# Buffers for gathered keys and values in the sample attention of a decoder step: keys 1 to 2, values 2 to 1, given free in halves

## The chip, the cores and the metric

One core of a Trainium2 (trn2) chip runs the whole program. The metric is the device time of one execution in microseconds (us); smaller is better. TensorE's clock has two levels, 1.2 and 2.4 GHz; the profile gives the granted share of the higher one.

## The reference, cut to what matters

One step of a decoder layer for 256 prompt tokens and 8 sample sequences of 8 new tokens each, model width 1024, all float32. Forgetting attention ("fox") and block-sparse attention ("moba") have 8 heads of 64 each. Each sample sequence attends to 1024 cached positions, which lie in 8 pages of 128 rows that a page table scatters over the cache.

```python
past_k = cache_k[page_table].reshape(DB, -1, H, Dh)
past_v = cache_v[page_table].reshape(DB, -1, H, Dh)
k_all = jnp.concatenate([past_k, k], axis=1)
v_all = jnp.concatenate([past_v, v], axis=1)
out = fox_attend(q, k_all, v_all, F[..., past_len:], F, q_pos, k_pos)
```

The moba heads do the same with another score bias, and drop the worst of four blocks of 256 positions. The two outputs are normalised, go through one output projection and then through a mixture of 32 experts (top 2 of a group), and a final norm.

For one sequence the keys of both groups are 2 x 1024 x 512 x 4 bytes = 4.2 MB, and its values as much.

## The kernel before, in words

The instruction streams of the engines are written by hand, one function each, and synchronised by counting semaphores. SBUF's large part is `ring`, three slots of 32 KB a partition (`slot[0]` to `slot[2]`, line 155). The first 190 us load the modulation and projection weights through these slots (SP's queue), project, and do the prompt's attention. The part after 408 us is the output projection (L1808), routing, and the experts, whose weights SP's queue streams through the same memory (L436 on).

Between them is the sample attention, one sequence `p` after the other (`NB` = 8). TensorE's order of work is the loop at L1785. For each `p` it

- turns the keys of sequence `p + 1` (`turn_keys`, L1700): 16 tiles, each four 128x128 transposes (L1712) into one of four PSUM banks. ScalarE empties the even tiles (L760) and VectorE the odd ones (L1178), into SBUF; a tile may only begin when the tile four before it is out of its bank (L1710). Each tile raises `kt_tp` by one;
- turns the output of `p - 1` (`turn_output`, L1768) and scores sequence `p + 1` (`pair_scores`, L1715 to L1734);
- turns the probabilities of `p` (`turn_pair`, L1742), and multiplies them by the values (`pair_values`): 64 matmuls of L1755 over the cached values, the first 32 for the rows `q` = 0 and the others for `q` = 1, and 8 of L1760 for the tokens' own values. The last one raises `v_done`.

VectorE works out the score maxima (L1189 to L1199), ScalarE the exponentials (L766), and VectorE scales the output (L1212).

The cached rows come by indirect transfers issued on POOL (`load_rows`, L546): one gather (L550) brings 128 rows of 8 KB, 1 MB, for one group `g` and one half `q`. So a sequence takes four gathers for its keys and four for its values. One function issues them all in program order:

```python
load_keys(0)
load_values(0)
load_values(1)
...
load_keys(1)
for p in range(2, NB):
    load_keys(p)
    load_values(p)
```

Keys live in `slot[0]`. `load_keys(p)` waits until the first 8 tiles of sequence `p - 1` are turned, issues the two gathers of fox, waits for the other 8, and issues those of moba. Values alternate between `slot[1]` and `slot[2]`; `load_values(p)` waits until all of `pair_values(p - 2)` is done and issues four gathers. So in the steady state POOL issues four gathers of values at the start of a turn, two of keys right behind them, and two of keys at the turn's end. On TensorE, `turn_keys` waits for `k_in` of its group, and `pair_values` for `v_in` of its buffer (L1747) before the first matmul.

SP's queue loads the output projection's weights (`w_out`, 4.2 MB, L433) into `slot[0]` once `kt_tp` tells that all keys are turned, and the first two experts' weights (L441 to L443) once the last `v_done` is in.

Of the kernel before, what the change touches and what calls it, by code (L numbers as in the profile page):

```python
# [27 lines left out]
P = 128  # L28
# [3 lines left out]
NB = 8  # L32
# [93 lines left out]
def trunk_kernel(nc, ins, outs):  # L126
# [5 lines left out]
    cache_k, cache_v = [cache_fox_k, cache_moba_k], [cache_fox_v, cache_moba_v]  # L132
# [9 lines left out]
    with ExitStack() as ctx:  # L142
# [3 lines left out]
        def sem(name):  # L146
            return ctx.enter_context(nc.semaphore(name))
# [7 lines left out]
        slot = [ring[:, i * SLOT:(i + 1) * SLOT] for i in range(RS)]  # L155
# [40 lines left out]
        v_row = sb("v_row", [P, 2 * NB], I32)  # L196

        def region(a, n):
# [120 lines left out]
        ps = [ctx.enter_context(nc.psum_tensor(f"ps{i}", [P, 512], F32)) for i in range(8)]  # L319
# [3 lines left out]
        k_in = [sem(f"k_in{g}") for g in range(2)]  # L323
        v_in = [sem(f"v_in{i}") for i in range(2)]
# [14 lines left out]
            lg_ready sel_rdy rank_mm tabs slot h_out h_in0 h_in1 htok_tp htok_ev g2_tp g2_ev gt_mm gt_ev sort_tp  # L339
# [58 lines left out]
        def _(sp):  # L398
# [33 lines left out]
            sp.wait_ge(S["kt_tp"], 16 * NB)  # L432
# [8 lines left out]
            sp.wait_ge(S["v_done"], NB)  # L441
# [51 lines left out]
        def _(pool):  # L493
# [52 lines left out]
            def load_rows(cache, dst, p, inc):  # L546

                rows = cache[0].rearrange("r (l t) h d -> (r l) (t h d)", t=4)
                for q in range(2):
                    pool.indirect_dma_start(dst[:, 2048 * q:2048 * q + 2048], None, rows,  # L550
                                            bass.IndirectOffsetOnAxis(v_row[:, 2 * p + q:2 * p + q + 1], 0)
                                            ).then_inc(inc, 16)

            def load_keys(p):
                for g in range(2):
                    if p == 0:
                        pool.wait_ge(ring_free[0], 4)
                    else:
                        pool.wait_ge(S["kt_tp"], 16 * (p - 1) + 8 * (g + 1))
                    load_rows(cache_k[g], slot[0][:, 4096 * g:4096 * g + 4096], p, k_in[g])  # L560

            def load_values(p):
                if p < 2:
                    pool.wait_ge(ring_free[1 + p], 3 - p)
                else:
                    pool.wait_ge(S["v_done"], p - 1)
                for g in range(2):
                    load_rows(cache_v[g], slot[1 + p % 2][:, 4096 * g:4096 * g + 4096], p, v_in[p % 2])

            pool.wait_ge(S["v_row"], 4)  # L570
            load_keys(0)
            load_values(0)
            load_values(1)
            pool.wait_ge(S["out_moba"], 16 * 6)
            nc.gpsimd.memset(q_blk[:, 1], 0.0).then_inc(S["q_zero"], 1)
            load_keys(1)
            for p in range(2, NB):
                load_keys(p)
                load_values(p)
# [48 lines left out]
        def _(act):  # L628
# [274 lines left out]
            act.wait_ge(S["g2_tp"], 1)  # L903
            for hf in range(2):
                nc.scalar.copy(g2_row[:, 512 * hf:512 * hf + 512], ps[6 + hf][0:NSEQ, :]).then_inc(S["g2_ev"], 1)
            for r in range(6):
                act.wait_ge(S["gt_mm"], r + 1)
                t, hf = r // 2, r % 2
                n = TILES[t][1]
                nc.scalar.copy(g_tok[0:n, t, 512 * hf:512 * hf + 512], ps[r][0:n, :]).then_inc(S["gt_ev"], 1)  # L910
# [32 lines left out]
        def _(v):  # L943
# [264 lines left out]
            def pair_scaled(p):  # L1208
                v.wait_ge(S["v_done"], p + 1)
                if p:  # L1210
                    v.wait_ge(S["o_tp"], p)
                ts(o_nat, ps[3][:, 0:2 * P], inv1, None, ALU.mult).then_inc(S["o_set"], 1)  # L1212
# [250 lines left out]
        def _(pe):  # L1463
# [236 lines left out]
            def turn_keys(p):  # L1700
                for g in range(2):
                    pe.wait_ge(k_in[g], 16 * 2 * (p + 1))
                    kd = slot[0][:, 4096 * g:4096 * g + 4096].rearrange("p (q t n) -> p q t n", q=2, t=4)
                    for k in range(8):
                        c, q = k // 2, k % 2
                        j = 8 * g + k
                        if j == 1 and 2 <= p < 4:
                            pe.wait_ge(S["var_done"], p)
                        if j >= 4:
                            pe.wait_ge(S["kt_v" if j % 2 else "kt_a"], 8 * p + (j - 4) // 2 + 1)  # L1710
                        for t in range(4):
                            last = tp(ps[4 + k % 4][:, t * P:(t + 1) * P], kd[:, q, t, c * P:(c + 1) * P], ident)  # L1712
                        last.then_inc(S["kt_tp"], 1)
# [32 lines left out]
            def pair_values(p):  # L1746
                pe.wait_ge(v_in[p % 2], 64 * (p // 2 + 1))  # L1747
                if p:
                    pe.wait_ge(S["o_done"], 4 * p)
                vv = slot[1 + p % 2].rearrange("p (g q t n) -> p q t g n", g=2, q=2, t=4)  # L1750
                for q in range(2):
                    pe.wait_ge(S["p_ev"], 3 * p + q + 1)
                    for t in range(4):
                        for c in range(PC):
                            mm(ps[3][32 * c:32 * c + 32, 0:2 * P].rearrange("p (g n) -> p g n", g=2),  # L1755
                               p_turn[:, q, t, 32 * c:32 * c + 32], vv[:, q, t, :, c * P:(c + 1) * P],
                               start=(q == 0 and t == 0), stop=False)
                pe.wait_ge(S["p_ev"], 3 * p + 3)
# [199 lines left out]
            last.then_inc(S["g2_tp"], 1)  # L1958
# [33 lines left out]
```

## Time and profile before

| | us |
|---|---|
| median of 3 runs | 771.01 (770.86 to 772.52) |
| the profiled execution | 774.0 |
| its span on the core | 772.1 |
| mean granted TensorE clock | 0.926 of 2.4 GHz |
| TensorE busy (matmul) | 629.3, 82% of the span |
| VectorE, ScalarE, POOL busy | 306.2, 189.6, 144.1 |
| moved by DMA | 233.2 MB, mean 302 GB/s |

The rows further down come from that profiled execution. A row of the timeline gives start and duration in us, the engine, the line, the operation, the tensors (out<-in), a count, and in brackets how long the engine was idle before it and what ended the wait. PE is TensorE's matmul side, PEld its weight loads, DVE VectorE, ACT ScalarE, POOL GpSimd, SPq the queue of SyncE. A row of windows gives for a stretch its length, busy time (and count) of PE, PEld, DVE, ACT and POOL, the granted clock, the DMA engines' busy share, and GB/s. Ends of matmuls are modelled. Releasers are inferred.

### The profile page before, as it was taken

The page shows a single profiled execution, that of the slowest core. Times are in us where ns is not written, and L with a number is a line of the kernel's source. Part 1 is how long each engine was busy: PE and PEld are TensorE (multiplying, and loading weights), DVE is VectorE, ACT ScalarE, POOL GpSimd, SP SyncE. Part 2 cuts the span into 40 slices and gives each one's busy share as a digit, 9 for nine tenths or more (in the row PEclk, how much of TensorE's full clock was granted, in tenths as well). Part 3 has the DMA queues.
Part 4 walks back from the last instruction along what each step waited for, and adds up shares of the span by engine and source line. Part 5 has one row for each costly group of instructions (what it writes and reads, how often), then busy time and mean ns, then how long its engine had stood idle before and what let it go on. Part 6 is the DMA issues. An engine that isn't in the chain of part 4 may idle for free.

```text
span 772.1 us, 11399 instructions
## 1 busy us (share of the span) xinstructions
PE 629.3 (82%) x4436; PEld 385.0 (50%) x4436; DVE 306.2 (40%) x778; ACT 189.6 (25%) x485; POOL 144.1 (19%) x179
## 2 busy tenths in 40 slices
PE   4789999997878998888999992498888687778770
PEld 2355546653565665565658791354444343434320
DVE  2411311212965454665543267234443333242307
ACT  1202000101854344333341142111111111111133
POOL 3020300211012222332200002012222211222130
PEclk9979999999999999989999996699999999999965
DMA  9998768973416689987988059579799999999442
GB/s 315 409 362 301 254 249 309 359 299 121 186 53 252 239 350 409 371 346 306 368 361 325 2 209 408 204 274 418 306 416 417 417 416 417 416 417 416 170 143 74
DMA packets 48607, 233.23 MB, mean 302 GB/s; under 512 B 6452, under 2 KB 6637, under 8 KB 32052
## 3 DMA queue, kind: packets, MB, share of 16 engines
q1 hardware_dynamic: 30242, 145.80, 47.3%
q0 software_dynamic: 15344, 79.96, 27.1%
q10 hardware_dynamic: 2978, 6.88, 2.5%
q8 instruction: 29, 0.48, 0.2%
q14 instruction: 14, 0.11, 0.0%
HBM read 220.51 MB, written 17.87 MB: 309 GB/s over the span
## 4 chain that ended last, share of the span: by engine, by line
PE 59%; DMA 21%; DVE 10%; ACT 4%; issue 2%; ACTq 1%; SPq 1%; POOL 1%; another core or an unknown queue 1%; POOLq 0%; DVEq 0%
DMA ring<-w 12%; PE ps L1887 11%; PE ps L1605 9%; PE ps L1712 7%; PE ps L1808 5%; DMA ring<-w_in 4%; PE ps L1609 4%; PE ps L1732 4%; PE ps L1755 3%; DVE work L1399 2%; PE ps L1723 2%; PE ps L1504 2%; PE ps L1896 2%; DMA ring<-w_ada 2%; PE ps L1964 1%
## 5 line engine op out<-in xcount | busy, mean ns | idle before, releaser
L1887 PE MATMUL ps<-ring,work 128*64 128x256 f32 x960 | 121.8, 412 | 19.0 <-DMA ring<-w 15.9
L1887 PEld LDWEIGHTS ps<-ring,work 128*64 128x64 f32 x960 | 74.8, 147 | 57.7 <-issue 29.1
L1712 PE MATMUL ps<-cst,ring 128*128 128x128 f32 x512 | 68.9, 292 | 14.8 <-DVE work L1178 9.9
L1605 PE MATMUL ps<-xh,ring 128*128 128x320 f32 x256 | 73.1, 445 | 7.1 <-DMA ring<-w_in 7.1
L1399 DVE TENSOR_SCALAR work<-work 128x128 f32<-128x128 f32 x32 | 15.7, 491 | 145.0 <-ACT work L850 145.0
L1712 PEld LDWEIGHTS ps<-cst,ring 128*128 128x128 f32 x512 | 60.3, 149 | 24.6 <-DVE work L1178 13.0
L1605 PEld LDWEIGHTS ps<-xh,ring 128*128 128x128 f32 x256 | 49.4, 196 | 29.1 <-DMA ring<-w_in 7.3
L1178 DVE COPY work<-ps 128x512 f32<-128x512 f32 x64 | 43.6, 691 | 37.3 <-PE ps L1712 35.6
L1896 PE MATMUL ps<-ring,work 128*64 128x512 f32 x240 | 56.8, 593 | 0.7 <-ACT work L854 0.7
L602 POOL DMA_INDIRECT scr_y<-work,y_row x32 | 31.5, 984 | 113.4 <-DVE work L1410 104.4
L760 ACT COPY work<-ps 128x512 f32<-128x512 f32 x64 | 36.6, 591 | 48.5 <-PE ps L1712 44.0
L850 ACT ACTIVATE work<-ps 128x128 f32<-128x128 f32 x32 | 8.9, 278 | 138.9 <-PE ps L1887 138.9
L1609 PE MATMUL ps<-ring,xh 128*128 128x512 f32 (+1 forms) x96 | 42.4, 594 | 0.0
L1808 PE MATMUL ps<-xh,ring 128*128 128x256 f32 (+2 forms) x192 | 38.6, 362 | 0.0
L1029 DVE TENSOR_SCALAR work<-ps 128x320 f32<-128x320 f32 (+2 forms) x11 | 6.0, 545 | 81.2 <-PE ps L1605 54.5
L596 POOL COPY work<-work 128x512 f32 x32 | 19.6, 612 | 94.4 <-PE ps L1887 74.7
L1808 PEld LDWEIGHTS ps<-xh,ring 128*128 128x128 f32 x192 | 31.6, 191 | 6.7
L550 POOL DMA_INDIRECT ring<-cache_fox_k,v_row x16 | 15.1, 947 | 99.0 <-PE ps L1504 60.3
L550 POOL DMA_INDIRECT ring<-cache_fox_v,v_row x16 | 15.0, 938 | 98.1 <-PE ps L1760 64.7
L1399 DVE RECIPROCAL work<-work 128x128 f32<-128x128 f32 x32 | 30.5, 953 | 1.1
L661 ACT ACTIVATE work<-ps 128x320 f32<-128x320 f32 (+2 forms) x11 | 5.3, 481 | 104.4 <-PE ps L1605 71.8
L1755 PE MATMUL ps<-ring,work 128*32 128x256 f32 x512 | 29.3, 380 | 1.8 <-ACT work L776 1.8
(372 smaller groups left out, 842.4 us busy)
## 6 DMA issues: line engine op xcount, KB each, us to landing
ring<-w SPq DMA_DIRECT2D x90, 1024.0 KB
ring<-w_ada SPq DMA_DIRECT2D x4, 4096.0 KB, 14.1
ring<-w_ada SPq DMA_DIRECT2D x4, 2048.0 KB, 16.0
ring<-w_in SPq DMA_DIRECT2D x2, 4096.0 KB, 34.2
ring<-w_in SPq DMA_DIRECT2D x2, 2048.0 KB
ring<-w_out SPq DMA_DIRECT2D x1, 4096.0 KB, 17.3
work<-w SPq DMA_DIRECT2D x3, 1024.0 KB, 8.3
scr_y<-work POOLq DMA_DIRECT2D x1, 2304.0 KB, 15.4
```

The source lines that it names most:

```text
L602: pool.indirect_dma_start(y_halves, bass.IndirectOffsetOnAxis(y_row[:, e:e + 1], 0), y_st[:, e % 2, :], None, bounds_check=2 * ASSIGN - 1, ...
L760: nc.scalar.copy(dst, src).then_inc(S["kt_a"], 1)
L1178: nc.vector.tensor_copy(dst, src).then_inc(S["kt_v"], 1)
L1399: steps = [lambda: ts(s, s, 1.0, None, ALU.add), lambda: nc.vector.reciprocal(s, s), lambda: tt(s, s, a, ALU.mult), lambda: tt(hid[:, par, ...
L1605: last = mm(ps[r % 4][:, 0:NT], wv[:, k, col:col + P], hT[:, k, :], start=(k == 0), stop=(k == KC - 1))
L1609: last = mm(ps[r % 4][0:n, :], hT[:, k, t0:t0 + n], wv[:, k, col:col + W], start=(k == 0), stop=(k == KC - 1))
L1712: last = tp(ps[4 + k % 4][:, t * P:(t + 1) * P], kd[:, q, t, c * P:(c + 1) * P], ident)
L1732: last = mm(ps[q][32 * c:32 * c + 32, :], q_blk[:, g, p, c, :], kt[g][:, c, 512 * q:512 * q + 512], start=False, stop=(g == 1))
L1755: mm(ps[3][32 * c:32 * c + 32, 0:2 * P].rearrange("p (g n) -> p g n", g=2), p_turn[:, q, t, 32 * c:32 * c + 32], vv[:, q, t, :, c * P:(c + ...
L1808: last = mm(ps[OUT_BANK[r]][:, 0:t1 - t0], wv[:, k, m * P:(m + 1) * P], oT[:, k, t0:t1], start=(k == 0), stop=(k == KC - 1))
L1887: last = mm(o, h_cur[:, par, c, :], w[:, c, f], start=(c == 0), stop=(c == KC - 1))
L1896: last = mm(ps[2 + par][BLK * hf:BLK * hf + BLK, :], hid_t[:, par, f, :], w2_rows[k][f][:, 512 * hf:512 * hf + 512], start=(f == 0), stop= ...
```

## The change

Keys get two buffers, `slot[0]` and `slot[1]`, alternating by sequence, each with its own semaphores. Values get one, `slot[2]`, whose halves `q` = 0 and `q` = 1 have a semaphore each; `pair_values` raises `v_done` after the first half too, so it counts two a sequence, and waits for each half just before its matmuls. POOL issues the gathers in another order: keys of 0 and 1, values of 0, then keys of 2, and in the loop keys of `p + 2` ahead of values of `p`. `w_out` goes to `slot[0]` once seven sequences' keys are turned. One semaphore, `g2_tp`, is merged into `gt_mm` in the gate rows at the end.

```diff
-            sp.wait_ge(S["kt_tp"], 16 * NB)
+            sp.wait_ge(S["kt_tp"], 16 * (NB - 1))
...
-            sp.wait_ge(S["v_done"], NB)
+            sp.wait_ge(S["v_done"], 2 * NB)
...
             def load_keys(p):
                 for g in range(2):
+                    if p < 2:
+                        pool.wait_ge(ring_free[p], 4 - p)
+                    else:
+                        pool.wait_ge(S["kt_tp"], 16 * (p - 2) + 8 * (g + 1))
+                    for q in range(2):
+                        load_rows(cache_k[g], slot[p % 2][:, 4096 * g:4096 * g + 4096], p, q, k_in[g][p % 2])
+
+            def load_values(p):
+                for q in range(2):
                     if p == 0:
-                        pool.wait_ge(ring_free[0], 4)
+                        pool.wait_ge(ring_free[2], 2)
                     else:
-                        pool.wait_ge(S["kt_tp"], 16 * (p - 1) + 8 * (g + 1))
-                    load_rows(cache_k[g], slot[0][:, 4096 * g:4096 * g + 4096], p, k_in[g])
-
-            def load_values(p):
-                if p < 2:
-                    pool.wait_ge(ring_free[1 + p], 3 - p)
-                else:
-                    pool.wait_ge(S["v_done"], p - 1)
-                for g in range(2):
-                    load_rows(cache_v[g], slot[1 + p % 2][:, 4096 * g:4096 * g + 4096], p, v_in[p % 2])
+                        pool.wait_ge(S["v_done"], 2 * (p - 1) + q + 1)
+                    for g in range(2):
+                        load_rows(cache_v[g], slot[2][:, 4096 * g:4096 * g + 4096], p, q, v_in[q])

             pool.wait_ge(S["v_row"], 4)
             load_keys(0)
+            load_keys(1)
             load_values(0)
-            load_values(1)
             pool.wait_ge(S["out_moba"], 16 * 6)
             nc.gpsimd.memset(q_blk[:, 1], 0.0).then_inc(S["q_zero"], 1)
-            load_keys(1)
-            for p in range(2, NB):
-                load_keys(p)
+            load_keys(2)
+            for p in range(1, NB):
+                if p + 2 < NB:
+                    load_keys(p + 2)
                 load_values(p)
...
             def turn_keys(p):
                 for g in range(2):
-                    pe.wait_ge(k_in[g], 16 * 2 * (p + 1))
-                    kd = slot[0][:, 4096 * g:4096 * g + 4096].rearrange("p (q t n) -> p q t n", q=2, t=4)
+                    pe.wait_ge(k_in[g][p % 2], 16 * 2 * (p // 2 + 1))
+                    kd = slot[p % 2][:, 4096 * g:4096 * g + 4096].rearrange("p (q t n) -> p q t n", q=2, t=4)
...
             def pair_values(p):
-                pe.wait_ge(v_in[p % 2], 64 * (p // 2 + 1))
                 if p:
                     pe.wait_ge(S["o_done"], 4 * p)
-                vv = slot[1 + p % 2].rearrange("p (g q t n) -> p q t g n", g=2, q=2, t=4)
+                vv = slot[2].rearrange("p (g q t n) -> p q t g n", g=2, q=2, t=4)
                 for q in range(2):
+                    pe.wait_ge(v_in[q], 32 * (p + 1))
                     pe.wait_ge(S["p_ev"], 3 * p + q + 1)
                     for t in range(4):
                         for c in range(PC):
-                            mm(ps[3][32 * c:32 * c + 32, 0:2 * P].rearrange("p (g n) -> p g n", g=2),
+                            last = mm(ps[3][32 * c:32 * c + 32, 0:2 * P].rearrange("p (g n) -> p g n", g=2),
                                p_turn[:, q, t, 32 * c:32 * c + 32], vv[:, q, t, :, c * P:(c + 1) * P],
                                start=(q == 0 and t == 0), stop=False)
+                    if q == 0:
+                        last.then_inc(S["v_done"], 1)
...
             pe.wait_ge(S["hid_t"], NE)
             for k in range(KC):
                 last = tp(ps[6 + k // 4][0:NSEQ, k % 4 * P:(k % 4 + 1) * P], gate2[:, k, :], ident)
-            last.then_inc(S["g2_tp"], 1)
+            last.then_inc(S["gt_mm"], 1)
```

## Rows read from the trace of the kernel before

**Rows 1.** The chain that ended last, 220 to 412 us, shares by line

```profile
by line: PE ps L1712 29.6%; PE ps L1732 14.3%; PE ps L1755 13.3%; PE ps L1723 8.6%; DVE work L1178 4.0%; ACT work L760 3.0%; another core or an unknown queue 2.3%; ACT work L776 2.2%; PE ps L1760 2.1%; PE ps L1742 2.1%; PE ps L1774 2.0%; AC
```

**Rows 2.** Waits, 220 to 410 us: us in total, times, longest

```profile
PEld ps L1712 <- DVE work L1178: 13.0, 13, 3.1
...
PEld ps L1712 <- DMA ring<-cache_fox_k,v_row: 0.8, 1, 0.8
```

**Rows 3.** Windows of six of the eight turns (columns as told above)

```profile
221.30:230.12 8.82, 8.82 (x67) 8.82 (x67) 5.00 (x8) 4.52 (x8) 1.88 (x2) 0.81 0.16 44
...
262.17:272.41 10.24, 8.02 (x67) 7.07 (x67) 5.23 (x8) 4.87 (x10) 5.64 (x6) 1.00 0.78 290
...
308.51:319.96 11.45, 9.43 (x66) 8.15 (x67) 5.23 (x8) 5.58 (x14) 5.63 (x6) 0.86 0.88 333
...
332.17:343.57 11.40, 9.12 (x65) 7.92 (x66) 5.23 (x8) 5.63 (x15) 5.63 (x6) 0.87 0.83 323
...
357.51:367.77 10.26, 8.03 (x67) 7.08 (x67) 5.23 (x8) 5.59 (x14) 5.64 (x6) 1.00 0.77 309
...
379.79:388.37 8.58, 7.63 (x66) 7.10 (x67) 5.23 (x8) 5.41 (x14) 3.75 (x4) 1.00 0.81 284
```

**Rows 4.** Timeline, 286 to 296 us (start, duration, engine, line, idle before)

```profile
286.15 5.02 PE L1712 MATMUL ps<-cst,ring 128*128 128x128 f32 x44
...
286.52 0.94 POOL L550 DMA_INDIRECT ring<-cache_fox_v,v_row  x1 [11.66 <-PE ps L1760]
...
289.46 0.59 ACT L760 COPY work<-ps 128x512 f32<-128x512 f32 x1 [0.29 <-PE ps L1712]
...
290.76 0.69 DVE L1178 COPY work<-ps 128x512 f32<-128x512 f32 x1 [1.04 <-PE ps L1712]
...
292.18 0.59 ACT L760 COPY work<-ps 128x512 f32<-128x512 f32 x1 [2.13 <-PE ps L1712]
...
293.60 0.69 DVE L1178 COPY work<-ps 128x512 f32<-128x512 f32 x1 [2.15 <-PE ps L1712]
...
295.07 1.29 DVE L1178 COPY work<-ps 128x512 f32<-128x512 f32 x2 [0.78 <-PE ps L1712]
```

**Rows 5.** Timeline of POOL, 226 to 229 us

```profile
226.89 0.95 POOL L550 DMA_INDIRECT ring<-cache_fox_k,v_row  x1 [22.87 <-PE ps L1712]
...
228.14 0.94 POOL L550 DMA_INDIRECT ring<-cache_fox_k,v_row  x1 [0.30 <-issue]
```

**Rows 6.** Windows: rates of the transfers, GB/s in the last column

```profile
226.89:229.00 2.11, 2.11 (x22) 2.11 (x21) 1.75 (x3) 1.34 (x3) 1.80 (x2) 1.00 0.23 39
...
229.00:240.00 11.00, 9.68 (x87) 5.43 (x84) 4.88 (x13) 3.35 (x7) 1.96 (x3) 1.00 0.94 372
...
289.00:295.00 6.00, 4.13 (x33) 3.23 (x31) 2.08 (x3) 1.93 (x4) 3.76 (x4) 1.00 0.95 366
...
396.00:398.00 2.00, 1.83 (x36) 1.39 (x40) 1.90 (x7) 0.66 (x3) 0.00 (x0) 1.00 1.02 420
```

**Rows 7.** Timeline, 386 to 404 us

```profile
388.39 0.37 SPq L433 DMA_DIRECT2D ring<-w_out  x1
...
396.17 3.66 PE L1755 MATMUL ps<-ring,work 128*32 128x256 f32 x64 [0.22 <-ACT work L776]
...
403.06 3.66 PE L1755 MATMUL ps<-ring,work 128*32 128x256 f32 x64 [0.22 <-ACT work L776]
```

**Rows 8.** The chain in order of time (start, us, what)

```profile
320.88 1.91 PE ps L1723 x4
...
344.93 3.21 PE ps L1723 x4
...
406.72 0.61 PE ps L1760 x8
...
585.41 5.38 PE ps L1887 x32
...
593.64 3.62 PE ps L1887 x32
```

More of the change, by code:

```diff
@@ L322, in trunk_kernel @@
         ring_in = [sem(f"ring_in{i}") for i in range(RS)]
-        k_in = [sem(f"k_in{g}") for g in range(2)]
-        v_in = [sem(f"v_in{i}") for i in range(2)]
+        k_in = [[sem(f"k_in{g}_{i}") for i in range(2)] for g in range(2)]
+        v_in = [sem(f"v_in{q}") for q in range(2)]
         ring_free = [sem(f"ring_free{i}") for i in range(RS)]
@@ L338, in trunk_kernel @@
             vl hx osq ossq on_done osq_s ossq_s wo_mm wo_done sq2 ssq2 h2_normed h2_prompt r_mm
-            lg_ready sel_rdy rank_mm tabs slot h_out h_in0 h_in1 htok_tp htok_ev g2_tp g2_ev gt_mm gt_ev sort_tp
+            lg_ready sel_rdy rank_mm tabs slot h_out h_in0 h_in1 htok_tp htok_ev g2_ev gt_mm gt_ev sort_tp
             sorted_a sorted_v h_mm h_exp hid hid_tp hid_t y_ev_a y_ev_v y_dma0 y_dma1 ov_in ov_hx ov_h ov_exp
@@ L544, in _, with load_rows @@
             nc.gpsimd.memset(q_blk[:, 0], 0.0).then_inc(S["q_zero"], 1)
-            def load_rows(cache, dst, p, inc):
+            def load_rows(cache, dst, p, q, inc):
                 rows = cache[0].rearrange("r (l t) h d -> (r l) (t h d)", t=4)
[L549 to L552, printed above, removed]
+                pool.indirect_dma_start(dst[:, 2048 * q:2048 * q + 2048], None, rows,
+                                        bass.IndirectOffsetOnAxis(v_row[:, 2 * p + q:2 * p + q + 1], 0)
+                                        ).then_inc(inc, 16)
@@ L901, in _ @@
                     store_overflow(i)
-            act.wait_ge(S["g2_tp"], 1)
+            act.wait_ge(S["gt_mm"], 1)
             for hf in range(2):
@@ L906, in _ @@
             for r in range(6):
-                act.wait_ge(S["gt_mm"], r + 1)
+                act.wait_ge(S["gt_mm"], r + 2)
                 t, hf = r // 2, r % 2
@@ L1208, in pair_scaled @@
             def pair_scaled(p):
-                v.wait_ge(S["v_done"], p + 1)
+                v.wait_ge(S["v_done"], 2 * p + 2)
                 if p:
```

## The prediction

> **What bounds the kernel now.** I read the chain that ended last for the attention stretch first, then the waits, then the eight turns one by one. The span before the sequences and the experts after them keep their code, so only the stretch from 221 to 408 us matters, plus whatever reaches its end. There the chain is TensorE almost throughout: turning keys (L1712) has 29.6%, scoring (L1732) 14.3%, values (L1755) 13.3%, and no transfer of the cache is on it [rows 1]. The waits agree. The one wait for cached keys is 0.8 us, and TensorE's weight loads for the turns wait 13.0 us for VectorE's evictions [rows 2]. So one buffer for the keys was enough: the reader must not expect the second one to remove a stall for data.
>
> The stall that exists is inside the turns. A turn of 64 transposes has 7.0 to 7.1 us of weight loads, but with six gathers issued on POOL in it, it takes 10.24 us (262.17) or 10.26 us (357.51); with four, at the end, 8.58 us [rows 3]. Of two more, at 308.51 and 332.17, each takes 1.2 us more because the granted clock fell to 0.86 and 0.87 in them [rows 3]. Close up, at 286 us, TensorE ran 44 transposes in one piece up to 291.2, yet the copies that empty their banks start at 290.76, 292.18 and 293.60, 1.42 us apart; after 295.07 they come together again [rows 4]. POOL issued its six gathers, 0.94 us each, from 286.52 on, so for some 7 us [rows 4]. The tiles are turned and the news of it is held back, once for each gather after the second; with four banks, TensorE then waits. In the first turn (221.30) two gathers were issued, at 226.89 and 228.14, and TensorE stayed busy for the whole 8.82 us [rows 3, 5]; data flowed only from 229 [rows 6]. So two readings are open: a gather delays TensorE when data of the cache is flowing already, or when it is the third or later in a row.
>
> **The change, part by part.**
>
> Second keys buffer: no instruction is added, the 32 key gathers move one sequence ahead of need. Worth 0 (bounds 0 and 0.8): the 0.8 us wait for keys [rows 2] is one spell in eight sequences, at the first of these turns, and VectorE holds that turn up anyway. If it is real and free, 0.8 us are gained, 0.1% of the time. The cover is the work of one more turn and scoring.
>
> Order on POOL: the same 64 gathers of 0.94 us. Before, four of values and two of keys follow each other from the start of a turn. After, two of values are issued halfway through L1755, two at its end (the turn starts with them), and two of keys when half of the turn is through; the last two of keys fall in the scoring in both kernels, where TensorE needs no banks back. POOL waits between them, but nothing else is queued behind it in this stretch. By the first reading the turn still meets four gathers with data flowing (two of values, two of keys): 10.25 us stays. By the second it meets two: 8.58 us. I take the first, 0 us for these four turns (262.17, 286.22, 308.51, 332.17), because the first turn's two gathers, free of charge, came before any data flowed [rows 5, 6], so they say nothing for two with data flowing; the nearest rows with data flowing, 289 to 295 at 366 GB/s, have the delay [rows 4, 6]. Bounds: 0 and 4 x (10.25 - 8.58) = 6.7 us gained; below nothing, 1.4 us a turn lost if a value gather also meets one tile more.
>
> The turn at 357.51: its key gathers were sequence 7's; after, these went out a turn earlier, so it meets four gathers like the last one. Gain 10.26 - 8.58 = 1.7 us, from rows 3. W_out's load, one issue on SP, moves up to this turn's end too. It was issued at 388.39 and used after 406.72 + 0.61 [rows 7, 8]; nobody waited, so 0, and it leaves the last values' transfer alone.
>
> Clock: the two turns with a clock below 0.9 cost 11.45 + 11.40 - 2 x 10.25 = 2.4 us, and the scoring after the second has 3.21 us for L1723 where it is 1.91 elsewhere, 1.3 us [rows 3, 8]. Such a fall follows a stretch in which TensorE is held. Splitting the hold in two shorter ones may keep the clock up. Gain between 0 and 3.7 us; I take half, 1.9 us.
>
> Values in one buffer: here the price is. In seven of eight sequences the values have a whole turn and scoring between issue and use, 379.79 to 396.17 for the shortest [rows 3, 7], 16.4 us, and the transfer of 4.2 MB takes 13, as worked out below. Sequence 7's have neither: L1755 for sequence 6 is followed by sequence 7's at once, at 396.17 and 403.06, with 403.06 set by ScalarE's exponentials [rows 7]. Before, sequence 7's values had been in the other buffer. After, their first half can only be issued when sequence 6's first half is read: 396.17 + 3.66 / 2 + 0.3 for POOL to wake (the gather at 286.52 comes 0.37 after the turn's start, which follows the last value matmul [rows 4]) = 398.3. How long four gathers take from rest: issue at 226.89, data from 229 (39 GB/s before it, 372 after [rows 5, 6]), 4.2 MB at that rate are 11.3 us, so over at 240.3, 13.4 us after the issue; I take 13.5. Those four came in two pairs, as here. The first half is in after 2.1 us to the first data, 5.6 for 2.1 MB at 372 GB/s and 0.5 for the last completions, 8.2 us, at 406.5; TensorE, ready at 403.06, waits 3.4 us, works 1.8 and waits again until 411.8. Then 1.83 us for the second half and 0.61 for the own keys [rows 8]: 414.3, where it was 406.72 + 0.61 = 407.3. That is 7.0 us, and all of it is on the path: the normalised output, the out projection and all the experts start behind it. Bounds: at the 420 GB/s of a stretch that is full [rows 6], 12.1 us and 5.6 us lost; with 1.5 us for a late engine, 8.5 us lost.
>
> The rate of the rows is against the Trainium skill here. Its page "DMA: Bandwidth & Descriptors", section "Anatomy of one DMA — SWDGE (gpsimd) path", fits a transfer as 2.0 us plus bytes at 436 GB/s; as an estimate from that page four gathers would be in after 11.6 us and the loss would be 5.1 us, a forecast 1.9 us lower than mine. The trace's 13.4 us decides.
>
> Clock after that wait: TensorE's first 32 matmuls after a wait for expert weights take 5.38 us and the next 3.62 [rows 8], the engine resuming at the lower of its two clocks. One such resume costs 1.76 us. Two waits of some 3.3 us are added. I take one, 1.8 us; bounds 0 and 3.5.
>
> The rest is 0. The experts' first loads wait on SP for the last values and go out 7 us later, but so does all that stands between them and the experts. The added waits of TensorE and POOL and the semaphore renamed in the gate rows change no order.
>
> Sum: +7.0 + 1.8 - 1.7 - 1.9 = +5.2 us. It is made on the profiled execution, 774.0 us with a span of 772.1, which is 3.0 above the median of 771.0; I put the sum on the median: 776.2 us.
>
> **The rivals.**
>
> *The order on POOL pays more than the last wait costs (faster).* If a gather only holds TensorE when it is the third or later in a row, the four turns go to 8.58 and give 6.7 us, the turn at 357.51 gives 1.7, and the clock stays up for 3.7: 12.1 us against 8.8, so 767.7 us. Its place is the four turns from 262.17 to 332.17; it decides from a turn shorter by 0.85 us with the clock back, (8.8 - 1.7 - 3.7) / 4, or by 1.3 us with half of it. For it: six gathers give four long steps, from 289.46 to 295.07 [rows 4], two less than gathers. Against it: in every case the data also started to flow at the third. The Trainium skill has a rule on its side, in "SBUF — State Buffer", section "Who interferes with whom", that DMA does not contend with a compute engine; by it flowing data could not be the condition and this rival would be the forecast. Chance 0.23.
>
> *The two sides cancel*, with turns shorter by about 0.9 us: 771 within 1.5. Chance 0.13.
>
> *The keys' second buffer does nothing and the clock gives nothing (slower by more).* Two slow resumes, no clock regained, a late engine: 8.5 + 3.5 - 1.7 = 10.3, or 781.3 us. Chance 0.22.
>
> *The forecast*, 774 to 779: 0.42.
>
> Where the last wait might not exist at all: only if sequence 7's values were requested before sequence 6's were read; the wait on POOL forbids it, so I give that nothing.
>
> **How the numbers follow.** The likeliest case gives 776.2 us. The range reaches from the faster rival to the slower one, 767.5 to 781.0, and leaves out less than 2 in 10. The cases of the forecast alone span 774 to 779. A measurement here can tell about 0.2%, 1.5 us, from no change. Faster 0.24, same 0.13, slower 0.63.
>
> **What would show each step.** TensorE waits for a transfer from the values' cache twice before the last two halves of L1755, near 403 and 408, for 6 to 8 us in all; in the profile of before no such line exists. Transfers go quiet for about 2 us near 399 and then run until about 411. The first four full turns stay at about 10.2 us; at 8.6 the faster rival is right. The sixth is 8.6. Waits of the turns for VectorE fall slightly. If the waits at the end are under 4 us, or the sum of turns falls by more than 6 us, the prediction is wrong.

## The result: 1.3% faster, against the forecast

The changed kernel takes 761.17 us (median of 10 runs, 758.03 to 764.43), the kernel before in the same session 772.31 (10 runs, 765.99 to 777.80). The ratio is 0.987, 95% interval 0.983 to 0.990. I had forecast 776.2 us and given a gain a chance of 0.24. The profiled execution takes 759.74 us with a span of 758.0, 14.3 and 14.1 us less than that of before.

First the costliest groups, from the page of the profile before (first line) and of the one after (busy us, mean ns | idle before, releaser):

```profile
L1712 PE MATMUL ps<-cst,ring 128*128 128x128 f32 x512 | 68.9, 292 | 14.8 <-DVE work L1178 9.9
...
L1714 PE MATMUL ps<-cst,ring 128*128 128x128 f32 x512 | 61.4, 283 | 2.8 <-DVE work L1180 2.8
L1714 PEld LDWEIGHTS ps<-cst,ring 128*128 128x128 f32 x512 | 59.1, 146 | 6.6 <-issue 3.3
...
L1757 PE MATMUL ps<-ring,work 128*32 128x256 f32 x512 | 31.4, 396 | 10.0 <-DMA ring<-cache_moba_v,v_row 8.5
```

The reader is to see both sides of the change in it. TensorE's idle time in the turns has gone from 14.8 us (L1712) to 2.8 (L1714, the same loop), and the wait of its weight loads for VectorE [rows 2] has left the top of the list. In its place stand 8.5 us in which L1757 waits for values. The turns one by one, in the view of windows, and three longer stretches:

```profile
220.81:229.66 8.85, 8.85 (x68) 8.85 (x67) 5.01 (x8) 4.50 (x8) 1.88 (x2) 0.81 0.18 43
261.27:268.47 7.20, 7.20 (x70) 7.20 (x67) 5.18 (x8) 4.49 (x8) 3.99 (x5) 1.00 0.93 364
282.21:289.42 7.21, 7.21 (x70) 7.21 (x67) 5.15 (x8) 4.47 (x8) 4.00 (x5) 1.00 0.91 332
301.39:308.64 7.25, 7.25 (x70) 7.19 (x67) 5.08 (x8) 5.55 (x15) 3.99 (x5) 1.00 1.01 421
320.61:327.91 7.30, 7.30 (x70) 7.19 (x67) 5.10 (x8) 5.36 (x16) 3.99 (x5) 1.00 1.00 415
339.88:347.13 7.25, 7.25 (x70) 7.19 (x67) 5.15 (x8) 5.55 (x15) 2.12 (x3) 1.00 1.02 420
362.27:369.47 7.20, 7.20 (x70) 7.20 (x67) 5.33 (x8) 4.50 (x8) 1.87 (x2) 1.00 1.03 422
284.00:312.00 28.00, 27.78 (x279) 20.09 (x281) 18.36 (x43) 15.69 (x34) 12.50 (x14) 1.00 1.01 411
...
342.00:372.00 30.00, 26.82 (x260) 19.10 (x258) 16.83 (x41) 12.35 (x30) 4.69 (x6) 1.00 1.02 415
```

Beside [rows 3]: the six turns from 262 on took 8.6 to 11.5 us and take 7.20 to 7.30. That is 43.4 us where it was 62.2 (the five shown and 10.28 for the one at 286): 18.8 us less. They do so at full clock, with two gathers of values and two of keys issued in each of the first four, and the last four of them while the transfers move 415 to 422 GB/s (the first two at 364 and 332). The last rows show that the DMA engines are full from 284 to 372; the stretch between them, 312 to 342, moves 421 GB/s.

The close view of the turn at 282, in the timeline, answers to [rows 4]:

```profile
282.21 7.20 PE L1714 MATMUL ps<-cst,ring 128*128 128x128 f32 x64
...
283.40 0.94 POOL L549 DMA_INDIRECT ring<-cache_fox_v,v_row  x1 [0.93 <-PE ps L1764]
...
284.64 0.94 POOL L549 DMA_INDIRECT ring<-cache_moba_v,v_row  x1 [0.30 <-issue]
...
285.53 0.59 ACT L762 COPY work<-ps 128x512 f32<-128x512 f32 x1 [0.29 <-PE ps L1714]
...
286.40 0.59 ACT L762 COPY work<-ps 128x512 f32<-128x512 f32 x1 [0.29 <-PE ps L1714]
286.44 0.94 POOL L549 DMA_INDIRECT ring<-cache_fox_k,v_row  x1 [0.86 <-PE ps L1714]
```

TensorE's 64 transposes are one piece, and ScalarE's copies keep coming 0.87 us apart while POOL issues. The gathers are now in pairs, and between two pairs POOL is idle for 0.9 us where two gathers of a pair have 0.3.

The other side, at the end of the loop, in the chain in order of time:

```profile
342.31 17.48 DMA ring<-cache_moba_v,v_row
359.84 1.93 PE ps L1757 x32
...
377.29 3.66 PE ps L1757 x64
380.95 1.42 PE ps L1764 x8
382.62 0.94 POOL ring L549
383.87 9.58 DMA ring<-cache_moba_v,v_row
393.49 1.93 PE ps L1757 x32
395.42 0.61 PE ps L1764 x8
397.03 3.46 PE ps L1812 x16
```

and of the same stretch the timeline:

```profile
347.16 0.37 SPq L433 DMA_DIRECT2D ring<-w_out  x1
...
359.84 1.93 PE L1757 MATMUL ps<-ring,work 128*32 128x256 f32 x32 [2.96 <-DMA ring<-cache_moba_v,v_row]
...
379.51 0.94 POOL L549 DMA_INDIRECT ring<-cache_fox_v,v_row  x1 [14.70 <-PE ps L1757]
...
388.56 3.64 PE L1757 MATMUL ps<-ring,work 128*32 128x256 f32 x32 [4.21 <-DMA ring<-cache_moba_v,v_row]
...
393.49 1.93 PE L1757 MATMUL ps<-ring,work 128*32 128x256 f32 x32 [1.29 <-DMA ring<-cache_moba_v,v_row]
```

Sequence 7's values make TensorE wait 4.2 and 1.3 us, and the 32 matmuls between take 3.64 us in place of 1.83, because the clock has fallen to the lower level in the wait (granted: 0.50 in them, 1.00 in the 32 at 393.49). Sequence 5's second half makes it wait 3.0 us as well: it lands 17.5 us after its gather, with w_out's 4.2 MB asked for 5 us behind it.

**Where the time went.** From the first turn to the out projection (408.17 - 221.30 before, 396.87 - 220.81 after) the loop is 10.8 us shorter. The six turns give 18.8, the turn at 236 gives 0.4, the scoring after the two turns with a low clock gives 2.1 (1.9 of it after 332, of which L1723 [rows 8] is 1.3). The two waits take 3.2 and, with the slow clock, 7.6. That leaves 0.3 us unplaced. Of the other 3.3 us between the two spans, 0.5 lie before the loop and 2.8 behind it, in code that the change leaves as it is but for one renamed semaphore. The medians differ by 11.1, about what the loop gives.

### The profile page after: what moved, and what is told of

Its sections match the earlier page's. It is cut to its first block, busy times and chain, and to the rows that moved or that the text cites. A ratio compares the mean times of both kernels' runs of the same rounds, so it can differ in the third digit from the quotient of the medians.

```text
span 758.0 us, 11407 instructions
## 1 busy us (share of the span) xinstructions
PE 622.1 (82%) x4436; PEld 383.4 (51%) x4436; DVE 305.4 (40%) x778; ACT 189.9 (25%) x485; POOL 143.7 (19%) x179
## 4 chain that ended last, share of the span: by engine, by line
PE 59%; DMA 24%; DVE 9%; ACT 3%; issue 2%; POOL 1%; SPq 1%; ACTq 1%; POOLq 0%; DVEq 0%
DMA ring<-w 12%; PE ps L1891 11%; PE ps L1607 10%; PE ps L1714 7%; PE ps L1812 5%; DMA ring<-w_in 4%; PE ps L1611 4%; DMA ring<-cache_moba_v,v_row 4%; PE ps L1757 3%; PE ps L1734 3%; DVE work L1401 2%; PE ps L1506 2%; PE ps L1900 2%; PE ps L1725 2%; DMA ring<-w_ada 2%
## 5 line engine op out<-in xcount | busy, mean ns | idle before, releaser
L1891 PE MATMUL ps<-ring,work 128*64 128x256 f32 x960 | 120.1, 407 | 17.7 <-DMA ring<-w 14.7
L1714 PE MATMUL ps<-cst,ring 128*128 128x128 f32 x512 | 61.4, 283 | 2.8 <-DVE work L1180 2.8
L1714 PEld LDWEIGHTS ps<-cst,ring 128*128 128x128 f32 x512 | 59.1, 146 | 6.6 <-issue 3.3
L1180 DVE COPY work<-ps 128x512 f32<-128x512 f32 x64 | 43.6, 690 | 14.1 <-PE ps L1714 13.3
L1757 PE MATMUL ps<-ring,work 128*32 128x256 f32 x512 | 31.4, 396 | 10.0 <-DMA ring<-cache_moba_v,v_row 8.5
```

The source lines that it names most:

```text
L1180: nc.vector.tensor_copy(dst, src).then_inc(S["kt_v"], 1)
L1757: last = mm(ps[3][32 * c:32 * c + 32, 0:2 * P].rearrange("p (g n) -> p g n", g=2), p_turn[:, q, t, 32 * c:32 * c + 32], vv[:, q, t, :, c * ...
L1891: last = mm(o, h_cur[:, par, c, :], w[:, c, f], start=(c == 0), stop=(c == KC - 1))
```

## The experiments

The theory after the first look: a turn is held up by gathers that follow each other on POOL in a row (theory 1), and the change broke the rows up by accident of its waits. The rival: the buffers did it, by giving the keys more lead (theory 2). And for the end: the two waits are on the path. Ratios are to the kernel before in the same session (its medians: 774.4 for kernels 1 to 4, 771.8 for 5, 7, 9 and 10, 772.9 for 6, 8 and 11, 771.6 for 12).

**1. The changed kernel with the row put back.**

```diff
-                        pool.wait_ge(S["v_done"], 2 * (p - 1) + q + 1)
+                        pool.wait_ge(S["v_done"], 2 * (p - 1) + 2)
```

> The changed kernel, but both halves of the values wait for the whole of the sequence before, so POOL issues four gathers of values in a row and the two of keys right behind them. Theory 1 (a gather holds TensorE's semaphore news when it is the third or later in a row on POOL): the turns of keys go from 7.2 us back to about 10.2, the kernel loses most of 12 us, about 770 us. Theory 2 (it depends on which buffers and halves the gathers fill, not on how they follow each other): turns stay at 7.2 us; only the values come 2 us later, 761 to 764 us.

Measured: 780.45 us, ratio 1.009 (1.005 to 1.013). Turns in its windows, one with six gathers in a row and one with four:

```profile
265.79:276.42 10.63, 8.09 (x70) 7.13 (x67) 5.23 (x8) 4.41 (x8) 5.65 (x6) 1.00 0.81 297
...
356.72:365.44 8.72, 7.86 (x70) 7.13 (x67) 5.23 (x8) 5.46 (x15) 3.75 (x4) 1.00 0.92 347
```

The hold is back with the new buffers in place: theory 2 falls. The time is 10 us above what I expected. In the profiled executions the loop is 16.8 us longer than the changed kernel's, 15.3 of them in the six turns, and 4.2 us lie ahead of the first turn, in code that is the same. With the hold and the end waits both there the kernel is slower than before: a loss at the end as I forecast it is real (here TensorE waits 7.2 and 1.3 us, more than in the changed kernel, since the first half's gathers are asked for later too), and what I missed is the gain on the other side.

**2 and 3. The kernel before with the row broken**, once by waits for tiles of the turn, once by POOL's own idling: four memsets of 64 columns, each waiting for the one ahead of it.

```diff
                 for g in range(2):
+                    if p >= 2 and g == 1:
+                        pool.wait_ge(S["kt_tp"], 16 * p + 5)
                     load_rows(cache_v[g], ...
...
                 for g in range(2):
+                    if p >= 2 and g == 1:
+                        pause()
                     load_rows(cache_v[g], ...
```

(Each has a second such place, ahead of the keys' first pair.)

> The kernel before, with its buffers and order, but POOL waits for tiles of the turn between the pairs of gathers (after two of values until tile 5, before two of keys until tile 13), so no run is longer than two inside a turn. Theory 1: turns of 7.2 to 8 us instead of 10.2, and with no wait at the end for values, 750 to 757 us. Theory 2: turns stay at 10.2 us, 770 to 774 us.

> The kernel before, with four small memsets of POOL, one after the other, between the pairs of gathers, and no wait for another engine. Theory 1 with any pause being enough: turns of 7.2 to 8 us, 752 to 760 us. If it takes a wait for TensorE and not a pause: turns stay at about 10.2 us, 770 to 774 us.

Measured: 760.23 us, ratio 0.981 (0.976 to 0.986), and 755.82 us, ratio 0.975 (0.970 to 0.980). The first misses its forecast of 750 to 757 us: its wait between the values' gathers was met already when POOL came to it, so that rows of four were left and its turn at 262 takes 8.69 us. The idling left pairs (windows of its first two full turns, then its timeline):

```profile
262.12:269.32 7.20, 7.20 (x70) 7.20 (x67) 5.33 (x8) 4.50 (x8) 5.03 (x13) 1.00 0.71 246
283.07:291.61 8.54, 7.43 (x70) 7.19 (x67) 5.33 (x8) 4.50 (x8) 6.07 (x14) 1.00 0.92 343
```

```profile
263.74 0.94 POOL L551 DMA_INDIRECT ring<-cache_fox_v,v_row  x1 [0.30 <-issue]
264.67 0.81 POOL L560 MEMSET idle<- 128x64 f32 x4
265.74 0.95 POOL L551 DMA_INDIRECT ring<-cache_moba_v,v_row  x1 [0.27 <-POOL idle L560]
...
287.89 3.71 PE L1725 MATMUL ps<-cst,ring 128*128 128x128 f32 x32 [1.11 <-DMA ring<-cache_moba_k,v_row]
```

No buffer moved, no wait for another engine was added, and the turn at 262 falls from 10.24 to 7.20 us: the gathers' spacing on POOL does it alone. The next turns show the next limit. They take 8.4 to 8.7 us (one 11.3, with a clock of 0.85 in it; the last, 7.25) because the keys themselves are late, as the last row says; from 283 on turns start 20.4 to 20.7 us apart where the changed kernel's are 19.2 apart. Here, as an estimate from these distances, a second buffer for the keys would be worth some 1.4 us a sequence, which it was not as long as the hold was there.

**4. The changed kernel with sequence 7's values asked for early**, in the keys' slot that sequence 6 has left.

```diff
-                        load_rows(cache_v[g], slot[2][...
+                        load_rows(cache_v[g], slot[0 if p == NB - 1 else 2][...
...
-            for p in range(1, NB):
+            for p in (1, 2, 3, 4, 5, 7, 6):
...
-            sp.wait_ge(S["kt_tp"], 16 * (NB - 1))
+            sp.wait_ge(S["kt_tp"], 16 * NB)
```

(The gathers of sequence 7's values wait until seven sequences' keys are turned. w_out then goes to `slot[1]`; experts 0 and 3 are loaded first.)

> The changed kernel, but sequence 7's values go to slot 0 (free once seven sequences' keys are turned), are issued ahead of sequence 6's, and w_out goes to slot 1 after the last turn; the load orders of experts 1 to 3 follow from it. If the waits of TensorE for values of sequences 6 and 7 are on the path as read from the trace (3.1 and 7.1 us), they go and the kernel gains 8 to 10 us on the changed one, 751 to 754 us. If the end is bound by the total of the transfers or by ScalarE instead, the gain is under 4 us.

Measured: 756.22 us, ratio 0.974 (0.969 to 0.979), 5 us below the changed kernel and not 8 or more. (The two come from different sessions. By their ratios they are some 10 us apart; in the profiled executions this loop is 3.6 us shorter. So the size of this gain is open, its sign is not.) The timeline says where the rest is:

```profile
375.61 1.93 PE L1760 MATMUL ps<-ring,work 128*32 128x256 f32 x32 [0.22 <-ACT work L781]
381.06 3.64 PE L1760 MATMUL ps<-ring,work 128*32 128x256 f32 x32 [3.52 <-DMA ring<-cache_moba_v,v_row]
388.85 4.15 PE L1760 MATMUL ps<-ring,work 128*32 128x256 f32 x64
```

Sequence 7 no longer waits; sequence 6 does, with w_out asked for at 367.8 ahead of its need.

**5 to 8. Where w_out goes.** In the changed kernel w_out also waits for the values of sequence 6 (kernel 5), or of sequence 5 (kernel 6); in kernel 4, for both halves of sequence 6 (kernel 7), or for the first (kernel 8):

```diff
+            sp.wait_ge(v_in[1], 32 * (NB - 1))
...
+            sp.wait_ge(v_in[1], 32 * (NB - 2))
...
+            sp.wait_ge(v_in[1], 32 * (NB - 1))
...
+            sp.wait_ge(v_in[0], 32 * (NB - 1))
```

> The changed kernel, with w_out's load also waiting until the values of sequence 6 are in, so that its 4.2 MB do not share the DMA engines with the values of sequence 5. Theory (w_out's load, issued at 347.16, is what made the values of sequence 5 land at 359.84, 17.5 us after their last gather, and TensorE wait 3.1 us in them): the 64 value matmuls at 354.9 take 3.7 us in place of 6.8, the values of sequence 7 still make TensorE wait some 7 us and perhaps 1 us more, since w_out's end now meets their start: 759 us beside 761.2 for the changed kernel, ratio to the kernel before 0.983 to 0.985. Rival (the values of sequence 5 are late because of their own place behind the keys of sequence 7, whatever w_out does): 6.8 us stay, 761 or above.

> The changed kernel, with w_out's load also waiting until the values of sequence 5 are in (the version before this one waited for those of sequence 6, and only moved the wait: the value matmuls of sequence 5 fell from 6.8 to 3.7 us, but those of sequence 7 began at 391.4 where the changed kernel's begin at 388.6). In that version the transfers fell to 166 and 55 GB/s from 354 to 362, and w_out fits there. Theory (w_out costs only by where it is asked for): it goes out at about 354 and is in before the values of sequence 6 are needed; the value matmuls of sequence 5 and 6 take 3.7 us each, those of sequence 7 are waited for as in the changed kernel, some 7 us; 3 us less than the changed kernel, 758 us, ratio 0.983 or a little less. Rival (the same bytes are late wherever w_out goes): the values of sequence 6 or 7 are later by as much, 761 to 762.

> The version with the values of sequence 7 in the keys' slot, with w_out's load also waiting until the values of sequence 6 are in. In that version the 64 value matmuls of sequence 6 took 9.09 us, because w_out shared the DMA engines from 367.8 on and these values landed at 381.0. Theory (the DMA engines are full there, so what is asked for first must be what is needed first): these matmuls take 3.7 to 4.5 us, w_out lands at about 387, before the out projection's start at 389; 750 to 752 us, ratio 0.969 to 0.971. Rival (the transfers are the bound whatever the order): the wait moves to w_out at the out projection and the time stays at 755 to 756.

> The version with the values of sequence 7 in the keys' slot, with w_out's load waiting until the first half of the values of sequence 6 is in (it waited for both halves in the version before this one: these values were no longer late, but w_out landed at 390.57, 3 us after the out projection could have begun, and the transfers had paused for about 2 us before it). Theory (the end of this loop is now set by bytes, and w_out's place is a balance): w_out goes out some 3 us earlier, lands at about 387.5, the second half of the values of sequence 6 is late by at most 1 us; 752 to 754 us, ratio 0.976 to 0.98 in the terms of the last session of runs. Rival (nothing is left here): 756 to 757.

Measured, in that order: 762.20 us (ratio 0.991, 0.987 to 0.994), 758.92 (0.985, 0.980 to 0.991), 756.83 (0.984, 0.979 to 0.988), 750.73 (0.974, 0.968 to 0.980). The first two, in the timeline:

```profile
356.54 3.66 PE L1758 MATMUL ps<-ring,work 128*32 128x256 f32 x64 [0.22 <-ACT work L779]
375.76 3.66 PE L1758 MATMUL ps<-ring,work 128*32 128x256 f32 x64 [0.22 <-ACT work L779]
391.43 3.40 PE L1758 MATMUL ps<-ring,work 128*32 128x256 f32 x32 [8.63 <-DMA ring<-cache_moba_v,v_row]
```

```profile
354.35 3.66 PE L1758 MATMUL ps<-ring,work 128*32 128x256 f32 x64 [0.22 <-ACT work L779]
373.65 1.93 PE L1758 MATMUL ps<-ring,work 128*32 128x256 f32 x32 [0.22 <-ACT work L779]
378.50 1.93 PE L1758 MATMUL ps<-ring,work 128*32 128x256 f32 x32 [2.91 <-DMA ring<-cache_moba_v,v_row]
386.44 3.31 PE L1758 MATMUL ps<-ring,work 128*32 128x256 f32 x32 [3.42 <-DMA ring<-cache_moba_v,v_row]
```

Sequence 5's wait is gone in both, so w_out had made it. But the first has it back, and more, at sequence 7 (8.6 us where the changed kernel has 4.2; its loop is 3.5 us longer) and the second at sequence 6 (2.9 us). The 3 us that I expected came at most in small part: from the first turn to the out projection the second is 0.4 us shorter than the changed kernel, and the 2.2 us between their medians are within the spread. The rival, that the same bytes are late somewhere, holds, though the second one's 758.92 us is the number that I had given to the theory. Then the out projection's start in the third and the fourth:

```profile
390.61 6.67 PE L1816 MATMUL ps<-xh,ring 128*128 128x256 f32 x16 [3.09 <-DMA ring<-w_out]
```

```profile
377.94 1.93 PE L1761 MATMUL ps<-ring,work 128*32 128x256 f32 x32 [0.72 <-DMA ring<-cache_moba_v,v_row]
382.69 3.66 PE L1761 MATMUL ps<-ring,work 128*32 128x256 f32 x64 [0.22 <-ACT work L782]
387.80 3.62 PE L1816 MATMUL ps<-xh,ring 128*128 128x256 f32 x16
```

The third moved the wait to w_out, as its rival had it, and then did its first 16 matmuls at a granted clock of 0.55, 6.67 us for 3.62. The fourth asks for w_out at 372.5 where the third does at 377.5, and has hardly a wait left. It has the lowest time of this study, 22 us below the kernel before in its session. Its ratio of 0.974 is no lower than those of kernels 3 and 4, which ran in another session; what sets it apart is the loop in the profiled executions, 166.3 us from the first turn to the out projection, where kernel 4 has 172.5, kernel 3 has 173.5 and the changed kernel 176.1.

**9 to 12. A count or a rate?** A row of three, and other pauses on the old buffers: one memset (`range(1)`) or two (`range(2)`) where kernel 3 has four, and two ahead of every single gather.

```diff
                     for g in range(2):
+                        if p and g:
+                            pool.wait_ge(S["v_done"], 2 * (p - 1) + 2)
                         load_rows(cache_v[g], ...
...
-                        pool.wait_ge(S["kt_tp"], 16 * (p - 2) + 8 * (g + 1))
+                        pool.wait_ge(S["kt_tp"], 16 * (p - 2) + (12, 16)[g])
...
-                for _ in range(4):
+                for _ in range(1):
...
                 for q in range(2):
+                    if p >= 2:
+                        pause()
                     pool.indirect_dma_start(...
```

> The changed kernel, with one gather of a value half held until the other half is read too, so that the turn starts with three gathers in a row, and the key gathers after them put off by four tiles so that they do not join the row. Theory (each gather after the second in a row holds one step of the turn for about 1.42 us; rows of four gave 8.7 us and rows of six 10.65 us, where rows of two give 7.2): one held step a turn, of which the four banks hide up to 1.3 us: turns of 7.3 to 7.9 us, copies with one gap of 1.4 us in each, 762 to 764 us. Rival (only from the fourth gather on, or any regrouping costs the same as four): no gap at all and 7.2 us, 761; or 8.7 us and 768.

> The kernel before with one tiny memset on POOL, in place of four, between the two pairs of value gathers and before the keys' first pair. Theory (what matters is that POOL's gathers are not back to back; how long the pause must be is not known; the changed kernel's own pauses are 0.6 us and more beyond the 0.3 us between two gathers of a row): if a fraction of a microsecond is enough, the first of the turns (at 262) takes 7.2 us and the time is that with four memsets, 755 to 757. Rival (it must be a pause of 0.6 us or more): the six gathers still count as one row, the turn takes 8.7 to 10.3 us, and the time is 765 to 774.

> The kernel before with two memsets on POOL at the same two places. One was not enough: pairs of gathers began 0.14 us later than in a row, and turns took 9.6 to 10.8 us. Four were: pairs began 0.77 us later and the first of these turns took 7.2 us. Two should give about 0.35 us. If any pause over 0.3 us resets what is counted, the turn at 262 takes 7.2 us and the time is 755 to 757; if it needs some 0.6 us, it takes 8.7 to 10.3 us and the time is 764 or more.

> The kernel before with two memsets on POOL ahead of every gather of sequences 2 to 7, not only between pairs, so that the six gathers of a row start evenly, some 1.6 us apart, where a row without memsets has 1.24 us. It tells a count from a rate. Rate (each gather leaves about 1.43 us of work behind it, in which TensorE's news waits once two are outstanding; rows at a mean distance of 1.31 us held the turns up fully, at 1.41 us in part, 1.55 us not at all): the mean distance is above 1.43 us, so the turn at 262 takes 7.2 to 7.4 us in spite of six gathers in it; later turns 8.3 to 8.7 us at most, since they wait for keys; 755 to 758 us. Count (the third gather holds the turn up unless a pause of some 0.6 us lies before it; a pause of 0.34 us did so in part): the turn at 262 takes 7.9 us or more, up to 10.

Measured, in that order: 759.01 us (ratio 0.987, 0.981 to 0.992), 766.18 (0.995, 0.991 to 0.998), 756.56 (0.983, 0.975 to 0.991), 758.34 (0.987, 0.980 to 0.993). One turn of each, in that order, in windows:

```profile
282.70:290.46 7.76, 7.42 (x70) 7.19 (x67) 5.23 (x8) 4.40 (x8) 3.97 (x5) 1.00 0.95 351
```

```profile
261.23:270.85 9.62, 7.86 (x70) 7.14 (x67) 5.24 (x8) 4.18 (x8) 5.96 (x8) 1.00 0.77 282
```

```profile
262.05:269.99 7.94, 7.74 (x70) 7.16 (x67) 4.85 (x8) 4.10 (x7) 5.69 (x10) 1.00 0.69 241
```

```profile
260.77:267.98 7.21, 7.21 (x70) 7.21 (x67) 5.33 (x8) 4.50 (x8) 5.40 (x15) 1.00 0.64 210
```

The first is under the 762 to 764 us that I expected, though its turn is as expected. Put beside the starts of the gathers on POOL (counted are those that begin over 0.1 us before the turn's end):

| kernel | gathers begun in the turn | us from one start to the next | mean | turn, us |
|---|---|---|---|---|
| before | 6 | 1.24 | 1.24 | 10.24 |
| one memset | 6 | 1.24, 1.38, 1.25, 1.37, 1.25 | 1.30 | 9.62 |
| waits for tiles | 4 | 1.24 | 1.24 | 8.69 |
| two memsets | 6 | 1.24, 1.59, 1.24, 1.89, 1.25 | 1.44 | 7.94 |
| three in a row | 3, and 2 after 3.4 us | 1.24 | 1.24 | 7.76 |
| changed kernel | 4, and 2 just before it | 1.24, 1.85, 1.24, 1.81, 1.24 | 1.48 | 7.20 |
| four memsets | 4 | 1.25, 2.00, 1.25 | 1.50 | 7.20 |
| two before each | 4, of a row of 8 | 1.59 | 1.59 | 7.21 |

The last line decides: four gathers of an even row, each 0.65 us after the end of the one before it, and no hold, where four at 1.24 us cost 1.5 us. The next turn of that kernel (281.72 to 290.12) has five of a row of eight in it, and its transposes are two whole pieces of 3.71 us with only a wait for keys between them. The same distance of 1.59 us between pairs alone leaves part of the hold. So it is neither the number of gathers alone nor one long pause, but how densely they follow each other. The trace's record of `kt_tp` shows the hold itself: before, in the turn at 262, it rises 0.01 to 0.02 us after the modelled end of each of the first seven tiles, and 0.3 to 2.9 us after the end of the next eight; in the last kernel of the table, in the turn at 260.77, 0.01 us after each of the first fourteen.

That each gather takes about 1.43 us of something that TensorE's news needs, the distance of the held copies in [rows 4], is my reading, and it is not shown. It gives the order of the lines and not their sizes: two memsets and the changed kernel lie at 1.44 and 1.48 us, and one is held for 0.7 us and the other not at all.

The three versions on the old buffers with two memsets or more end at 756 to 758 us, however well they space the gathers, since in all three the later turns wait for keys.

## Why the prediction was wrong

**The step that failed** is the one on the order on POOL: "I take the first, 0 us for these four turns". The second reading, that a gather delays TensorE when it is the third or later in a row, was in the text, had its row for it (six gathers, four long steps), and was set aside for a coincidence: data flowed in that stretch too. In the changed kernel the turn at 301 takes 7.25 us at 421 GB/s with four gathers in it, so flowing data is not what holds a turn up. The changed kernel's spacing lifts the hold from all six turns, and the pairs after a pause cost nothing: kernel 1 puts the row back and the hold with it, kernel 3 breaks it on the old buffers and the hold goes. Nor is the count the rule, as the second reading had it: the third and the fourth of a row cost nothing when they stand 1.59 us apart.

**The bound beside it was no bound.** I wrote "0 and 4 x (10.25 - 8.58) = 6.7 us", with 8.58 as what a turn costs without the hold. But the turn of 8.58 had four gathers in a row, and so two held steps of its own. The floor was in the same row: 7.07 to 7.10 us of weight loads [rows 3]. And 8.82 us for the first turn, which I read as two gathers' price at its best, had a clock of 0.81. With 7.2 as the floor the six turns are worth 62.2 - 43.4 = 18.8 us (2.4 of them by the clock), where I had 1.7 for them and 8.4 at most, and the clock apart. This is why even the faster rival, 767.7 us, stopped 6.5 us short. It named the right place and, but for the count, the right mechanism.

**The turn at 357.51** was given 1.7 us for fewer gathers and gave 10.26 - 7.25 = 3.0; the turn at 379.79, given nothing, gave 1.4.

**The clock** came back whole: 2.4 us in the two slow turns and 2.1 in the scoring after them, where I had seen only L1723's 1.3. I took half of 3.7 us.

**The wait for sequence 7's values** was right in its place and nearly in its size: 8.8 us forecast with the clock, 7.6 measured. The second half landed 14.0 us after the first gather, where I had 13.5. I had added a slow resume of 1.8 us on top of both waits; it falls between them, where TensorE had to wait anyway, so it is most of why the second wait was 1.3 us and not my 3.5. The first half landed 9.05 us after its first gather, where I had 8.2 with 0.5 us for the last completions. That term had no row behind it, nor had the 1.5 us for a late engine in my bounds, and no run shows either.

**w_out** was costed at 0 because "it leaves the last values' transfer alone". True of sequence 7's, not of sequence 5's: 3.2 us. I looked for who waits for w_out and not for who shares the engines with it. I had also counted 16.4 us of cover for every sequence's values but the last; with the shorter turn sequence 5's second half has 14.6, from its last gather at 342.31 to 356.87. And a transfer that was free at the old pace is not free at the new one: the loop asks for 8.4 MB every 19.2 us, which at 420 GB/s takes 20.0, so, by this estimate, from 284 on the engines fall behind a little with each sequence.

**The second keys buffer** was priced at 0, rightly for the kernel before. Once the turns are short it is worth some 1.4 us a sequence (the estimate from the kernel with four memsets). Still, the kernel with the old buffers and the pauses is faster than the changed one, 755.8 us against 761.2, ratios of 0.975 and 0.987 in their own sessions: what the change gained came by its order on POOL, and what its buffers gained in the steady state they gave back at the end.

## What to carry to other kernels

When an engine's news is held back, find the floor of the work without it (here the weight loads in the same row) and price every reading from that floor, not from the best instance, which may have a part of the same trouble. Two readings that a row cannot separate are a reason for a wide range on that term: the cheap test would have been a pause on POOL. And when a loop gets faster, redo the sum of its bytes: a transfer placed "where nobody waits" for it is then in somebody's way, and the last user of a shared buffer is where a missing second one is paid.

## What the runs showed of the hardware

- Indirect gathers of 1 MB issued on POOL 1.24 us apart delay the semaphore increments of TensorE: rows of 2, 3, 4 and 6 gave turns of 7.2, 7.8, 8.7 and 10.2 to 10.7 us. At 1.59 us apart four or five in a turn cost nothing. The increments of ScalarE and VectorE came through: before, every one that the trace holds of the copies of L760 and L1178 (57 and 60 of 64) comes within 0.02 us of its copy's end, and in the held turn at 286 TensorE went on at 291.51, 0.06 us after the copy that began at 290.76 [rows 4] had ended. What in the chip does the holding was not settled. The Trainium skill's page "Perfetto Trace Analysis", section "DMA Instruction — SWDGE (GPSIMD)", says that the profiled end of such an instruction is when the last of its processors has written its descriptors. No run here shows what goes on behind that end; the 0.94 us in the trace are shorter than the 1.43 us by which the news is held.
- The rule of the Trainium skill's page "SBUF — State Buffer", section "Who interferes with whom", that DMA does not contend with a compute engine, agrees with the turn at 362 of 7.20 us at 422 GB/s. It says nothing of the issue, which was the trouble.
- Eleven pauses of four tiny memsets, 0.8 us each, on an engine with time to spare, made this kernel 2.5% faster.
